# Sums of squares for a norm partly on GpSimd, and the last quarter of an FFN group by group

## The diff under test

For the norms after FFN 1 and after w_out, the squares of the first seven tiles of a group are added up on GpSimd (six adds into an f32 tile, the last of them into a bf16 tile), and two ones-products, one of that sum and one of the eighth square, take the place of eight. The pair goes out at the first `tick` after the eighth square; `tick(0)` now stands ahead of `norm_sq` in place of `tick(2)` behind it. The sum tiles lie over memory that is free in the stage. In the last quarter of both FFNs each group runs its six `gate_up` and then its `out_proj`; weight blocks are released in the last group.

```diff
@@ -280,6 +280,14 @@
         ktm.append(t)
         t, e = at("vtm%d" % i, [128, 4, 128], BF16, e)
         vtm.append(t)
+    mend = m0 + 33 * 1024 + 4 * KC * GW * 2
+    assert e <= mend
+    accF, e = at("accF", [128, GW], F32, e)
+    accA, e = at("accA", [128, GW], BF16, e)
+    accB, e = at("accB", [128, GW], BF16, mend)
+    e = scr + NSQ * 2 * GW
+    accL, e = at("accL", [128, GW], F32, e)
+    accM, e = at("accM", [128, GW], BF16, e)
     e = x_off
     kT, e = at("kT", [128, 2, NCH, 2, 64], BF16, e)
     Vb, e = at("Vb", [128, NCH, 2, 2, 65], BF16, e)
@@ -322,6 +330,7 @@
     r_sq = [R("sq%d" % i) for i in range(NSQ)]
     r_sqx = [R("sqx%d" % i) for i in range(8)]
     r_sl = [R("sl%d" % i) for i in range(3)]
+    r_acc, r_accb = R("accF"), [R("accA"), R("accB")]
     r_rst = [R("rst%d" % i) for i in range(2)]
     r_A = [[R("A%d_%d" % (j, g)) for g in range(NG)] for j in range(6)]
     r_Wo = [R("Wo0"), R("Wo1")]
@@ -437,6 +446,7 @@
     h_done = {}
     hq = []
     ng_ = {"sq": ()}
+    sqp = {}

     def norm_sq(key, g, kc, lo, n, gcol, x=False):
         sbk = 7 if x else 7 - g % 2
@@ -454,7 +464,27 @@
                  r=[rt, r_cb], w=[bank[sbk]])
             if kc == KC - 1:
                 norm_fin(key, g, lo, n, gcol, sbk)
-        lagq.append(mm)
+        if x:
+            lagq.append(mm)
+            return
+        late = key == "n3"
+        ac, rac = (accL, r_sl[0:2]) if late else (accF, [r_acc])
+        ab, rab = (accB, [r_accb[1]]) if g % 2 == 0 else (accM, [r_sl[2]]) if late else (accA, [r_accb[0]])
+        if kc == 0:
+            sqp[g] = (t, rt)
+        elif kc < KC - 1:
+            src, rsrc = (sqp[g][0], [sqp[g][1]]) if kc == 1 else (ac, rac)
+            dst, rdst = (ab, rab) if kc == KC - 2 else (ac, rac)
+            P.gps(lambda: G.tensor_tensor(out=dst[:, 0:n], in0=src[:, 0:n], in1=t[:, 0:n], op=ALU.add), r=rsrc + [rt], w=rdst,
+                  extra=ng_["sq"])
+        else:
+            def mm2():
+                P.pe(lambda: T.matmul(ps[:, sbk, 0:n], lhsT=cb[:, 0, :], rhs=ab[:, 0:n], start=True, stop=False),
+                     r=rab + [r_cb], w=[bank[sbk]])
+                P.pe(lambda: T.matmul(ps[:, sbk, 0:n], lhsT=cb[:, 0, :], rhs=t[:, 0:n], start=False, stop=True),
+                     r=[rt, r_cb], w=[bank[sbk]])
+                norm_fin(key, g, lo, n, gcol, sbk)
+            lagq.append(mm2)

     def norm_fin(key, g, lo, n, gcol, sbk):
         i = cnt["rst"] % 2
@@ -533,9 +563,9 @@
                                                      in1=X[g][:, m, lo[g]:lo[g] + n], op0=ALU.mult, op1=ALU.add),
                       r=[bank[bk]] + rx_, w=rx_)
                 drain(1)
+                tick(0)
                 if last and gcol_next is not None:
                     norm_sq(next_key, g, m, lo[g], n, gcol_next)
-                tick(2)
                 if last and store:
                     step = 2 if g == NG - 1 else 4
                     if m % step == step - 1:
@@ -564,6 +594,14 @@
                 rest = js[first_groups:]
             else:
                 rest = js
+            if qi == nq - 1:
+                for g in range(NG):
+                    for j in rest:
+                        gate_up(j, j - js[0], g)
+                        if g == NG - 1:
+                            release(blk0 + j)
+                    out_proj(qi, g, True)
+                continue
             for x, j in enumerate(rest):
                 for g in range(NG):
                     gate_up(j, j - js[0], g)
@@ -571,7 +609,7 @@
                 if x == 0 and qi + 1 < nq:
                     load_wo(qi + 1)
             for g in range(NG):
-                out_proj(qi, g, qi == nq - 1)
+                out_proj(qi, g, False)

     full = [0] * NG
     fn = [GW] * NG
```

## The program it belongs to

```python
x = x + 0.5 * SwiGLU_1(rmsnorm(x, g1))            # w_in 1024 x 5632, w_out 2816 x 1024
h = rmsnorm(x, g2); z = h @ w_in                  # [pool | q | k | v | gate_a | gate_b]
A = multiscale_pool(u) @ w_pool_proj              # causal windows 2, 4, 8, 16, linear map per channel group
B = sliding_window_gqa(q, k, v, sinks) @ w_attn_proj
x = x + (sigmoid(ga) * A + sigmoid(gb) * B) @ w_out
x = x + 0.5 * SwiGLU_2(rmsnorm(x, g3))

def rmsnorm(x, g):                                # x: float32
    return x * rsqrt(mean(x * x, axis=-1) + EPS) * g
```

## Where the time went without the edit

| | |
|---|---|
| time of the kernel before, undisturbed execution | 1492.36 us |
| profiled execution, its own time | 1493.88 us |
| its span, slowest of 8 cores (1487.2 to 1492.8) | 1492.8 us |
| PE (TensorE matmul) busy | 1444.9 us, 97% |
| DVE (VectorE) / ACT (ScalarE) / POOL (GpSimd) busy | 623.2 / 393.5 / 131.0 us |
| gate/up products, L510 | 3536, 667.1 us |
| out-projection products, L528 | 1760, 330.9 us |
| multiply of gate and up on DVE, L516 | 610 ns each |
| add to x on DVE, L532 | 611 ns each |
| square on ACT, L449 | 565 ns each |
| scaled write of hT on DVE, L467 | 677 ns each |

### Its profile

How to read it: one execution, slowest core, us unless ns; L and a number is a source line. 1 busy time by engine, 2 the same in 40 slices (tenths; PEclk the granted TensorE clock), 3 DMA queues, 4 the chain that set the end, 5 groups by cost and what they waited for, 6 DMA issues and landing times.

```text
span 1492.8 us, 23998 instructions; the slowest of 8 cores (1487.2 to 1492.8 us)
## 1 busy us (share of the span) xinstructions
PE 1444.9 (97%) x8341; PEld 789.1 (53%) x8341; DVE 623.2 (42%) x1200; ACT 393.5 (26%) x651; POOL 131.0 (9%) x202
## 2 busy tenths in 40 slices
PE   4889999999999999997999999999999999999998
PEld 2335555555555545454777555555555555555554
DVE  2333423522532286565666344475252262243235
ACT  3541011011011255555555222333101101100110
POOL 0000000000000025643000000000000000000000
PEclk9889999999999999999999999999999999999999
DMA  8805041041001242206111542205503203100005
GB/s 198 194 0 106 1 85 29 1 84 30 15 15 30 42 179 87 30 13 97 26 30 30 139 130 43 78 1 92 93 15 61 40 15 71 29 15 1 0 31 203
DMA packets 45557, 88.86 MB, mean 60 GB/s; under 512 B 25504, under 2 KB 29152, under 8 KB 44160
## 3 DMA queue, kind: packets, MB, share of 16 engines
q0 software_dynamic: 16464, 48.14, 19.1%
q1 hardware_dynamic: 28976, 39.18, 8.1%
HBM read 114.97 MB, written 18.38 MB: 89 GB/s over the span
## 4 chain that ended last, share of the span: by engine, by line
PE 90%; DMA 2%; DVE 2%; POOL 2%; issue 2%; ACT 1%; DVEq 0%; SPq 0%; POOLq 0%; ACTq 0%
PE ps L510 43%; PE ps L528 21%; PE ps L999 4%; PE ps L1045 4%; PE ps L1050 4%; PE ps L1066 4%; PE ps L826 2%; PE ps L1009 2%; PE ps L958 1%; DMA X<-xin 1%; PE ps L917 1%; PE ps L453 1%; DVE hT L467 1%; PE ps L762 1%; PE ps L986 0%
## 5 line engine op out<-in xcount | busy, mean ns | idle before, releaser
L510 PE MATMUL ps<-hT,ring 128*128 128x448 bf16 (+2 forms) x3536 | 667.1, 350 | 10.4 <-DVE hT L467 9.2
L510 PEld LDWEIGHTS ps<-hT,ring 128*128 128x128 bf16 x3536 | 348.6, 99 | 326.1 <-issue 31.3
L516 DVE TENSOR_TENSOR Abuf<-ps,sl 128x448 bf16<-128x448 f32 (+2 forms) x221 | 134.7, 610 | 512.6 <-PE ps L510 486.4
L528 PE MATMUL ps<-Abuf,Wo 128*128 128x448 bf16 (+1 forms) x1760 | 330.9, 347 | 0.0
L515 ACT ACTIVATE sl<-ps 128x448 bf16<-128x448 f32 (+2 forms) x221 | 117.2, 531 | 749.7 <-PE ps L510 747.5
L528 PEld LDWEIGHTS ps<-Abuf,Wo 128*128 128x128 bf16 x1760 | 172.1, 98 | 151.2 <-issue 0.2
L532 DVE SCALAR_TENSOR_TENSOR X<-ps,X 128x448 f32<-128x448 f32 (+1 forms) x320 | 195.5, 611 | 115.5 <-PE ps L528 114.1
L401 POOL DMA_DIRECT2D ring<-wst x71 | 38.0, 536 | 998.6 <-PE ps L510 642.7
L467 DVE SCALAR_TENSOR_TENSOR hT<-X,colv,rstd 128x448 bf16<-128x448 f32 (+1 forms) x112 | 72.9, 677 | 20.6 <-ACT rstd L464 20.6
L826 PE MATMUL ps<-hT,ring 128*128 128x448 bf16 (+1 forms) x320 | 63.7, 347 | 4.7 <-DVE ya L805 2.8
L999 PE MATMUL ps<-hT,ring 128*128 128x448 bf16 (+1 forms) x320 | 63.7, 342 | 2.3 <-ACT tg L1001 2.3
(11 more groups left out here) (106 smaller groups left out, 840.1 us busy)
## 6 DMA issues: line engine op xcount, KB each, us to landing
ring<-wst POOLq DMA_DIRECT2D x63, 512.0 KB, 5.2
Wo<-wo POOLq DMA_DIRECT2D x12, 768.0 KB, 8.6
xsp<-X SPq DMA_DIRECT2D x5, 1792.0 KB, 5.7
X<-xsp SPq DMA_DIRECT2D x5, 1792.0 KB, 18.0
X<-xin SPq DMA_DIRECT2D x8, 896.0 KB, 18.1
y_out<-X SPq DMA_DIRECT2D x6, 896.0 KB, 3.6
ring<-wst POOLq DMA_DIRECT2D x8, 384.0 KB, 8.3
Wo<-wo POOLq DMA_DIRECT2D x4, 512.0 KB, 4.9
```

Of the source, the lines that this page charges most:

```text
L510: P.pe(lambda: T.matmul(ps[:, bk, 0:n], lhsT=w[:, kc, 128 * half:128 * half + 128], rhs=hT[:, kc, c0s[g] + o_:c0s[g] + o_ + n], start=(kc ...
L516: P.dve(lambda: V.tensor_tensor(out=Abuf[:, jj, c0s[g] + o_:c0s[g] + o_ + n], in0=ps[:, bu, 0:n], in1=slt[i][:, 0:n], op=ALU.mult), r=[ban ...
L528: P.pe(lambda: T.matmul(ps[:, bk, 0:n], lhsT=Wo[b][:, jj, 128 * m:128 * m + 128], rhs=Abuf[:, jj, c0s[g]:c0s[g] + n], start=(jj == 0), sto ...
```

## Expected

The prediction took TensorE to bound the kernel almost everywhere (busy 1444.9 of 1492.8 us). It summed 1492.4 - 11.4 (products) - 1.5 (hT writes) + 2 (added costs) = 1481.5 us, with a range of 1475 to 1489.

## On the chip

Change in run time: +0.58%.

| | before | changed |
|---|---|---|
| time, median of undisturbed executions | 1492.6 us | 1500.85 us |
| ratio, with its 95% interval | 1 | 1.0058 (1.0034 to 1.0082) |
| profiled execution, its own time | 1493.88 us | 1500.63 us |
| span, slowest core | 1492.8 us | 1499.5 us |
| PE busy | 1444.9 us | 1438.3 us |

The change was forecast to gain 11 us and lost 8 us, although TensorE does less work.

The account below looks back on a forecast made before the run.

Parts of the forecast that it names:

- 60 products fewer, 11.4 us, all on the chain: Norms after FFN 1 and w_out: eight ones-products per group become two, each removed one saving 0.19 us, 11.4 us in all.
- 1.5 us from taking the writes of hT out of the out-projections: Last quarter: scaled hT writes run under gate/up work, not crowding VectorE in the out-projections; about 1.5 us of TensorE idleness regained.
- "About nothing" at the turns from gate/up to out-projection: Last product at each turn waits for VectorE's multiply (0.61 us) while 0.94 us of other products run; cost about nothing.
- GpSimd keeps up, at 926 ns an add: Six GpSimd sums per group: an f32 add of 128x463 takes 926 ns, under the 1.14 and 1.51 us of a step.
- 2 us for late memsets, bank 6 and late squares together: Charge of 2 us: memsets delayed behind last sums, bank 6 shared by gate/up and norm, w_out product awaiting the last square.
- the way to the other side: Mixer's start: late memsets and pooling adds block VectorE's queue for 15.3 us, eating the 12.9 us gained; about 1495 us.

## Review

### Why the prediction was wrong

The forecast was a gain of 11 us (from 1492.4 to 1481.5 us, with a range of 1475 to 1489); the changed kernel took 1500.85 us, a ratio of 1.0058 (1.0034 to 1.0082), and so lost 8 us.

**The main cause is where two memsets on GpSimd stand.** They clear the key and value tiles (kT, Vb) for the mixer, the stage with pooling and attention behind FFN 1, and take 15.2 us together. In the kernel before GpSimd reaches them during the last out-projections. In the changed kernel the sums of the last group stand ahead of them in GpSimd's in-order queue, so they start when FFN 1 ends. At the mixer's start VectorE then stands idle for 10.5 us, TensorE for 13.4 us instead of 2.0. With the memsets alone put ahead of the last group's work, and all else of the change kept, the kernel took 1490.07 us, 0.9975 (0.9964 to 0.9986) of the kernel before, and that wait of TensorE was 2.8 us. By the ratios that is 12 us better than the change (7 to 18 by the ends of the intervals) and turns its loss into a gain.

**Two waits led to the same queue.** VectorE's first copy of the mixer waits for a guard on the last operation of every engine, taken behind the memsets. With the guard taken ahead of them the kernel still took 1498.89 us, 1.0033 of the time before (1.0020 to 1.0046): the copy went out, and 4 us later VectorE stopped for 10.3 us at the write of ya (the pooled values), whose pooling adds on GpSimd come behind the memsets too. TensorE's waits at that place were then 2.3 and 6.3 us.

**The wait cost clock as well.** The granted clock fell to 0.81 while TensorE stood still and to 0.54 in the next 12 us, where it was 1.00 before. Of the two levels, 1.2 and 2.4 GHz, that is mostly the lower. Sixteen products of 128x320 took 4.27 us there instead of 2.27, and the delay grew from 10.9 to 13.4 us. Not all of this is due to the length of the wait: with the memsets moved and a wait of 2.8 us the same sixteen took 3.95 us. The mixer made up 3 us of the delay later, for two waits of TensorE there fell from 2.8 to 0.8 and from 1.8 to 0.9 us. The Trainium skill, "TensorE: Matmul & The Clock Gate", section "What's actually happening", says that the engine has just these two states and falls to 1.2 GHz when idle. The trace agrees that the clock falls while the engine stands idle; whether there are only two states its means over windows cannot show.

The steps of the prediction, in order:

- *60 products fewer, 11.4 us, all on the chain:* right. In w_out, where no wait came with it, the stretch fell from 63.9 to 58.7 us: 5.2 us of the 5.7 expected from half of the products. In FFN 1 the new waits cover the other half.
- *1.5 us from taking the writes of hT out of the out-projections:* did not show as a gain. The kernel before with only the new order of the last quarters (and FFN 1's last gate/up work held to six PSUM banks) took 1496.09 us, 1.0010 of before (1.0000 to 1.0020). But with the sums the move matters: with the sums kept and the old order put back the kernel took 1509.80 us, 1.0107 of before, because GpSimd's adds then run beside the writes of hT (974 ns each instead of 691). TensorE waited 10.1 us for sums, against 1.0 us in the changed kernel.
- *"About nothing" at the turns from gate/up to out-projection:* wrong for FFN 1, by 3.9 us (four waits of 0.95 to 1.06 us). I looked at the data that the products need, not at the PSUM banks into which they are written. One counter deals the banks out, modulo seven for gate/up and modulo six for the last out-projections, and the norm of every second group uses bank 6. Counted from the code, three of the four waits fall where the change of modulus gives out the bank that was written last, and one (1.06 us) where the norm needs bank 6 right after gate/up has written it. With gate/up held to six banks in the new order (and the norm left as before) not one of them was left. In FFN 2, where the modulus never changes, the last quarter grew by only 1.0 us.
- *GpSimd keeps up, at 926 ns an add:* nearly. That figure was a mean over several shapes; a sum of 128x448 takes 1034 ns. In the new order TensorE waited 1.0 us for it, once.
- *2 us for late memsets, bank 6 and late squares together:* **this is the step that failed.** The mechanism was named, and even offered as the way to the other side (about 1495 us), but the sum charged 2 us for all three without working them out. Net of what the mixer makes up, the memsets alone cost about 12 us by the run that moved them, and bank 6 cost 1.06 us (part of the 3.9 us above). Late squares cost nothing that shows: in w_out TensorE was busy throughout.

The terms give the outcome: 1492.8 - 11.4 (products, as forecast) + 12 (memsets) + 3.9 (turns in FFN 1) + 1.0 (sum) + 1.0 (turns in FFN 2) = 1499.3 us, against a span of 1499.5. The 12 us is rounded from two ratios with intervals, so the agreement is closer than the terms deserve. That the bank count alone, with the sums kept, removes the waits at the turns was not tried.

### What to carry to other kernels

Before giving an idle engine new work, look at what stands behind it in that engine's queue and who waits for that: a low busy share says nothing when the one long operation there ends just as the next stage begins. A guard on "the last operation of every engine" turns any such operation into a wait for all. Put long clears where the engine waits anyway, ahead of the new work. And where one counter deals out buffers from pools of two sizes, check at each switch that the next buffer is not the one just written.

### What the runs showed of the hardware

GpSimd's adds slow those VectorE operations that read two tiles from SBUF, and not those that read one from PSUM. Between 953 and 1025 us, around the w_out products, VectorE's groups before:

```profile
L1068 DVE SCALAR_TENSOR_TENSOR X<-ps,X 128x448 f32<-128x448 f32 (+1 forms) x40 | 23.9, 598 | 20.1 <-PE ps L1066 18.7 <-PE ps L453 1.2
L467 DVE SCALAR_TENSOR_TENSOR hT<-X,colv,rstd 128x448 bf16<-128x448 f32 (+1 forms) x33 | 21.2, 645 | 3.5 <-ACT rstd L464 3.5
```

and with the change:

```profile
L497 DVE SCALAR_TENSOR_TENSOR hT<-X,colv,rstd 128x448 bf16<-128x448 f32 (+1 forms) x31 | 28.6, 921 | 0.4 <-ACT rstd L494 0.4
L1106 DVE SCALAR_TENSOR_TENSOR X<-ps,X 128x448 f32<-128x448 f32 (+1 forms) x40 | 23.9, 597 | 9.6 <-PE ps L1104 7.8 <-PE ps L482 1.1 <-PE ps L484 0.4
```

The write of hT (x and rstd, both in SBUF, the cores' on-chip memory) went from 645 to 921 ns; the add to x (one input from PSUM) stayed at 598 and 597 ns. The Trainium skill, "SBUF — State Buffer", section "Who interferes with whom", says that an operation of VectorE with two SBUF inputs contends with a GpSimd instruction that reads SBUF, and one with at most one such input does not, outside its two-port modes; the traces agree on both. A memset on GpSimd, whose row shows no input, did not slow the write of hT: in the kernel before, the write took 0.67 us just ahead of the memset of kT and 0.68 us beside it (it ran from 549.45 to 557.01 us).

```profile
551.79 0.68 DVE L467 SCALAR_TENSOR_TENSOR hT<-X,colv,rstd 128x448 bf16<-128x448 f32 x1
```

In w_out the slower writes cost nothing, for TensorE was busy throughout (58.70 of 58.70 us).
